# A rebuilt two-layer diffusion kernel: folded Fourier branch, gates inside the values, all token tiles ahead of the modulation tiles

## What was changed

- Start: the token tiles are all loaded and transformed (first step in plain fp32, no high and low parts) and transposed; then TensorE multiplies the sixteen modulation tiles in fp32 with a 32-column operand into four groups of PSUM rows, and a small product adds the groups up. Nothing else of the layer starts before that.
- The keys of head 2 come first, with the reduction index outermost; its values carry the 16 gate columns (272 instead of 256). The second transform step runs between its value tiles in plain fp32, its result is spilled and read back later.
- The Fourier mixing moves behind keys, values and z_b. The channel transform uses the symmetry of cosine and sine: columns c and 256 - c of the weights are added and subtracted on VectorE (`fold`), so each group needs one real and one imaginary projection of 128 channels, plus one shared tile for the middle channels.
- Keys and values share two sets of buffers: the first two heads computed (2 and 3) are spilled and read back before their use.
- All 32 later modulation tiles are summed on VectorE during keys and values.
- In the heads ScalarE takes the exponential straight from the gate row with a bias; VectorE prepares only the 46 diagonal columns of each chunk.

The core of the diff:

```diff
+KV_ORDER = (2, 3, 0, 1)
 def weight_tiles():
-    t = [("wu", m) for m in range(KB)] + [("gates",)]
-    for h in range(HEADS):
-        t += [("k", 2 * h), ("k", 2 * h + 1), ("v", h, 0), ("v", h, 1)]
+    t = []
+    for h in KV_ORDER:
+        t += [("k", 2 * h), ("k", 2 * h + 1)]
+        t += [("vg", h, i) for i in range(3)] if h == FIRST else [("v", h, i) for i in range(2)]
     t += [("zb", m) for m in range(KB)]
+    t += [("e",)] + [(n, g) for g in range(GROUPS) for n in ("wa", "wb")]
...
             # SyncE
-            for i, blocks in enumerate((0, 1, 1, 2, 2, 2, 2, 0)):
-
-                spill(i)
-                for n in range(blocks):
-                    load_ada(more + n)
-                more += blocks
+            load_x(0)
+            sp.dma_start(tab1[:], tab1_in).then_inc(c_tab1, 16)
+            for i in range(1, NCH):
+                load_x(i)
+            for n in range(2 * KB):
+                load_ada(n)
...
             # TensorE
+            def ada_block(n):
+
+                k, rows = n % KB, bank[6 + n // KB]
+                pe.wait_ge(ada_landed[n], 16)
                 for half in range(2):
-                    ins = pe.matmul(rows[0:2, half, :], c_silu[:, :, n], ada_buf[n % NB_ADA][:, half * 512:half * 512 + 512],
-                                    start=(n == 0), stop=(n == KB - 1))
+                    to = 32 * (2 * (k % 2) + half)
+                    ins = pe.matmul(rows[to:to + 32, :], c_pad[:, k, :], ada_buf[n][:, half * 512:half * 512 + 512],
+                                    start=(k < 2), stop=(k >= KB - 2))
                 ins.then_inc(ada_used, 1)
...
-                if i == 4:
-                    pe.wait_ge(silu_c, 1)
-                if 4 <= i < NCX:
-                    ada_block(i - 4, ps[3])
-            for n in range(NCX - 4, KB):
-                ada_block(n, ps[3])
+                transposed(pair, x_raw[i], P).then_inc(RT.done, 1)
+            pe.wait_ge(pad_set, 1)
+            for n in range(2 * KB):
+                ada_block(n)
+                if n == KB:
+                    turn_rows(0)
+            turn_rows(1)
...
+            first_keys()
+            for n in range(len(VG_FROM)):
+                second_step(n)
+                first_values(n)
+            second_step(FG - 1)
...
+                elif job[0] == "wu":
+                    g, f = job[1:]
+                    ins = project(pair[:, 0, 0:NW], (("wa", "wb")[f], g),
+                                  (lambda k: xh_hi[:, k, f, :], lambda k: xh_lo[:, k, f, :]))
+                else:
+                    g = job[1]
+                    RA.read(pe, ("cf", g))
+                    for f in range(2):
+                        RA.read(pe, ("wu", g, f))
+                    for m in range(2):
+                        c = slice(m * P, (m + 1) * P)
+                        for f in range(2):
+                            ins = three(pair[:, m, 0:NW], cf_hi[g % 2][:, f, c], cf_lo[g % 2][:, f, c], u_hi[g % 2][:, f, :],
+                                        u_lo[g % 2][:, f, :], f == 0, f == 1)
...
             # ScalarE
+            def exponentials(h, j):
+
+                n = h * NCH + j
+                buf = p_buf[n % PB]
+                if n >= PB:
+                    act.wait_ge(pv_done, n - PB + 1)
+                    act.wait_ge(p_added, n - PB + 1)
+                for d, (a, b, at_) in enumerate(ranges(j)):
+                    if j >= NCC and d == 0:
+                        a, at_ = a + DIAG, at_ + DIAG
+                    elif j >= NCC:
+                        b -= DIAG
+                    if b > a:
+                        ins = act.activation(buf[:, at_:at_ + b - a], g_bc[:, d, a:b], ACT.Exp, scale=-1.0,
+                                             bias=cols[:, 0, j, HEADS * d + h:HEADS * d + h + 1])
...
             # VectorE
+            def fold(g):
+                a, b = (w_raw[SLOT[TI[(n, g)]]] for n in ("wa", "wb"))
+                for n in ("wa", "wb"):
+                    dve.wait_ge(w_landed[SLOT[TI[(n, g)]]], 16 * LOADS[TI[(n, g)]])
+                dve.tensor_tensor(a[:], a[:], b[:], ALU.add)
+                dve.drain()
+                dve.scalar_tensor_tensor(b[:], b[:], -2.0, a[:], ALU.mult, ALU.add).then_inc(w_folded, 1)
...
-            def exponent(h, j):
+            def diagonal(h, j):
...
-                for d, (a, b, at_) in enumerate(ranges(j)):
-                    dst, src = p_buf[n % PB][:, at_:at_ + b - a], g_bc[:, d, a:b]
+                a = DIAG * (j - NCC)
+                for d in range(2):
+                    dve.scalar_tensor_tensor(p_buf[n % PB][:, d * NW:d * NW + DIAG], g_bc[:, d, a:a + DIAG],
+                                             cols[:, 0, j, HEADS * d + h:HEADS * d + h + 1], mkd[:, d, :], ALU.subtract, ALU.max)
...
-                    if j in MORE_AT[h]:
-                        ada_more(more)
-                        more += 1
```

More of the change, by code:

```diff
@@ L147, in program @@
     LOADS = [b // RING + 1 for b in range(len(TILES))]
+    FOLDED = [t[0] in ("wa", "wb") for t in TILES]
+    LOWS = [sum(not f for f in FOLDED[:b + 1]) for b in range(len(TILES))]
     LATE = late_tiles()
@@ new lines, in program @@
+        k_t = [k_all[h % 2] for h in range(HEADS)]
+        v_tok = [v_all[h % 2] for h in range(HEADS)]
+        r = Region(KVB, W1)
+        x_raw = [r(f"x_raw{i}", [P, D]) for i in range(NCH)]
+        r = Region(W1, W2)
+        v_raw = [r(f"v_raw{i}", [P, D]) for i in range(3)]
+        xh_t = [r(f"xh_t{i}", [P, 256, C4]) for i in range(2)]
+        sq_junk = r("sq_junk", [P, D])
+        c_pad = r("c_pad", [P, KB, 32])
+        r = Region(W2, END)
+        tab1 = r("tab1", [P, FB // 2, DFT_M])
@@ L288, in program @@
[L288 to L296, removed]
+        G_AT = r.at
+        g_rows = r("g_rows", [64, 2, NW], F32R)
+        row_of = r("row_of", [64, 2 * HEADS], F32R)
@@ new lines, in program @@
+        jobs_a += [("rows",)]
+        jobs_a += [("zb", 0), ("mod2", 2), ("g1",)] + [("zb", i) for i in range(1, GROUPS)]
+        jobs_f = [("cf", 0), ("cf", 1), ("e",)]
+        for g in range(GROUPS):
+            jobs_f += [("wu", g, 0), ("wu", g, 1)]
+            jobs_f += [("yb", g - 1)] if g else []
+            jobs_f += [("cf", g + 1)] if 0 < g < GROUPS - 1 else []
+        jobs_f += [("yb", GROUPS - 1)]
+        jobs_a += jobs_f
+        RA = Ring("pair", sem, [ps[(i - len(jobs_a)) % 4][:] for i in range(4)], jobs_a)
@@ L541, in load, with load_to @@
                 sp.dma_start(w_raw[SLOT[b]][:], tiles[b]).then_inc(w_landed[SLOT[b]], 16)
+            def load_to(b):
+                for n in range(loaded[0], b + 1):
+                    load(TILES[n])
+                loaded[0] = b + 1
             def load_late(i):
@@ new lines, in _ @@
+            sp.dma_start(mkd[:], mkd_in).then_inc(c_sel, 16)
+            sp.dma_start(msel[:], msel_in).then_inc(c_sel, 16)
+            sp.dma_start(inval[:], inval_in.partition_broadcast(2 * HEADS)).then_inc(c_sel, 16)
+            load_to(TI[("k", K_ORDER[2])])
+            for g in range(FG):
+                spill_xh(g)
+                if g + 3 < FG:
+                    load_spilled(g + 3)
+            load_to(TI[("v", SECOND, 1)])
+            more_to(2)
+            load_to(TI[("k", K_ORDER[4])])
@@ new lines, in _ @@
+            more_to(4)
+            load_to(TI[("k", K_ORDER[5])])
+            more_to(8)
+            load_to(TI[("v", KV_ORDER[2], 1)])
+            sp.dma_start(wmask[:], wmask_in.partition_broadcast(P)).then_inc(c_sel, 16)
+            sp.wait_ge(kv_spilled[1], 32)
+            for n in range(NWT):
+                sp.dma_start(win_raw[n][0:WT, :], win_tok[n]).then_inc(x_landed[n], 16)
+            more_to(10)
+            load_to(TI[("k", K_ORDER[6])])
+            more_to(12)
+            load_to(TI[("k", K_ORDER[7])])
@@ L739, in _ @@
-            assert more == len(ada_later)
-            for i in range(late, RING_LATE):
+            RP.wait(sp, ("za", KB - 1))
+            load_to(len(TILES) - 1)
+            sp.wait_ge(y_done, HEADS)
+            sp.dma_start(cmask[:], cmask_in.partition_broadcast(P)).then_inc(c_cm, 16)
+            sp.dma_start(inv[:], inv_in.rearrange("g n -> (g n)").partition_broadcast(P)).then_inc(c_cm, 16)
+            sp.wait_ge(g1_spilled, 16)
+            sp.dma_start(g1_bc[:], g1_dram[:].partition_broadcast(P)).then_inc(c_g1, 16)
@@ L741, in _ @@
+            sp.wait_ge(y_low, KB)
+            sp.wait_ge(yf_low, KB)
+            for i in range(RING_LATE):
                 load_late(i)
[L742 to L744 removed]
+            RE.wait(sp, ("wo", KB - 1))
             sp.dma_start(f_g[:], fg_in.partition_broadcast(P)).then_inc(c_last, 16)
@@ L1168, in _ @@
                 ins.then_inc(RE.done, 1)
-            for half in range(2):
-                dst = RE.take(pe, ("g1", half))
-                pe.wait_ge(acc_done, 4)
-                pe.matmul(dst, ones[:], acc2[1][:, half * 512:half * 512 + 512], start=True, stop=True
```

(124 more changed lines are left out.)

1544 lines of the change are left out of this document (668 added, 876 removed).

## What the kernel has to compute

```python
# layer 0
mod_x = silu(c) @ ada_w[0] + ada_b[0]          # shift, scale, gate; the same from c_ctx for the context
hx = rmsnorm(x, norm_g[0]) * (1 + scale) + shift
p = hx @ win_even                              # q k v o z_a u_b z_b gates
qk = silu(short_conv(p[..., :2 * D_A], conv_qk))
h = mlstm_bidir(q, k, v, gates)                # forward and backward, starting from the context's state
h = sigmoid(o) * h;  h = h * rsqrt(mean(h * h) + EPS)
y_a = h * head_g * silu(z_a)
y = fft2(u_b.reshape(T, 4, 256), axes=(token, channel), norm='ortho').real
y_b = einsum('tgc,gcd->tgd', y, fourier_w) * silu(z_b)
x = x + gate_x * (concat(y_a, y_b) @ wout_even)
# layer 1
h = rmsnorm(x, norm_g[1]) * (1 + scale) + shift
u, z = split(h @ win_odd)
y = pool_w(box_mean(u, windows 2, 4, 8, 16) - u) * scale * silu(z)
x = x + gate_x * (y @ wout_odd)
return rmsnorm(x, final_g)
```

## The kernel as it stood

| | us |
|---|---|
| median of 2 runs | 1008.87 (1004.42 to 1013.32) |
| profiled execution | 1008.9 |
| span of its slowest core | 1007.3 (others 996.1 to 1006.2) |
| PE busy | 889.8 (88%) |
| PE weight load busy | 765.4 (76%) |
| VectorE busy | 524.1 (52%) |
| ScalarE busy | 313.6 (31%) |
| GpSimd busy | 291.1 (29%) |
| moved by DMA | 125.47 MB, mean 125 GB/s |

### Profiler output for the unedited kernel

One profiled execution on the slowest core, in us unless ns is written; L12 is line 12 of the kernel. 1 busy time (PEld: TensorE's weight loads), 2 busy tenths in 40 slices (PEclk: granted clock), 3 DMA queues, 4 the chain that ended last, 5 costly groups with the idle time before them and its releaser, 6 DMA issues.

```text
span 1007.3 us, 13668 instructions; the slowest of 8 cores (996.1 to 1007.3 us)
## 1 busy us (share of the span) xinstructions
PE 889.8 (88%) x5034; PEld 765.4 (76%) x5034; DVE 524.1 (52%) x612; ACT 313.6 (31%) x413; POOL 291.1 (29%) x180
## 2 busy tenths in 40 slices
PE   3562989999989999999999899898897897789996
PEld 2320679999889898999999587586694697769963
DVE  4420674442676513605023777777688764468102
ACT  7511542332311252222136317145155131221001
POOL 2300252222100305313163724726516432400000
PEclk9786669999989999999999999899999998989998
DMA  7352822212321114231646014223223259949850
GB/s 238 126 155 86 264 80 56 86 57 79 120 84 42 48 61 129 54 79 41 246 139 185 22 43 147 63 84 127 62 91 137 67 164 257 323 147 295 291 188 21
DMA packets 44249, 125.47 MB, mean 125 GB/s; under 512 B 11720, under 2 KB 15688, under 8 KB 43928
## 3 DMA queue, kind: packets, MB, share of 16 engines
q1 hardware_dynamic: 35288, 119.82, 37.2%
q10 hardware_dynamic: 8896, 4.78, 1.8%
HBM read 114.76 MB, written 9.83 MB: 124 GB/s over the span
## 4 chain that ended last, share of the span: by engine, by line
PE 58%; DVE 14%; DMA 8%; SPq 5%; DVEq 5%; ACT 5%; issue 4%; POOL 1%; ACTq 0%; POOLq 0%
PE ps L827 13%; PE ps L828 13%; PE ps L829 13%; PE ps L1197 6%; DMA ada<-in_ada_w 4%; DVE acc L1597 4%; PE ps L1105 3%; SPq L577 3%; PE ps L1227 3%; DMA st_scratch<-st 2%; SPq L585 2%; DVEq L1929 2%; PE ps L916 2%; PE ps L1112 1%; PE ps L1210 1%
## 5 line engine op out<-in xcount | busy, mean ns | idle before, releaser
L460 POOL TENSOR_TENSOR w_lo<-w_raw,w_hi 128x1024 fp32r<-128x1024 f32 x73 | 181.3, 2488 | 366.0 <-ACT w_hi L1244 361.9
L1105 PE MATMUL ps<-p_buf,v_tok 128*128 128x368 f32 (+7 forms) x320 | 80.7, 401 | 25.2 <-DVEq L2004 24.8
L1105 PEld LDWEIGHTS ps<-p_buf,v_tok 128*128 128x128 f32 x320 | 56.2, 202 | 55.6 <-issue 41.4
L1244 ACT ACTIVATE w_hi<-w_raw 128x1024 fp32r<-128x1024 f32 x73 | 75.8, 1052 | 52.6 <-DMA w_raw<-in_tiles 40.5
L827 PE MATMUL ps<-w_hi,h_hi 128*128 128x256 f32 x320 | 91.5, 286 | 0.0
L828 PE MATMUL ps<-w_lo,h_hi 128*128 128x256 f32 x320 | 91.1, 285 | 0.0
L829 PE MATMUL ps<-w_hi,h_lo 128*128 128x256 f32 x320 | 91.1, 285 | 0.0
L827 PE MATMUL ps<-hw,w_hi 128*128 128x368 f32 (+1 forms) x256 | 88.4, 345 | 0.6 <-issue 0.5
L828 PE MATMUL ps<-hw,w_hi 128*128 128x368 f32 (+1 forms) x256 | 85.9, 335 | 0.0
L829 PE MATMUL ps<-hw,w_lo 128*128 128x368 f32 (+1 forms) x256 | 85.7, 335 | 0.0
L827 PE MATMUL ps<-h_hi,w_hi 128*128 128x512 f32 (+1 forms) x216 | 76.7, 355 | 0.4 <-DVEq L1763 0.4
(11 more groups left out here) (276 smaller groups left out, 1900.7 us busy)
## 6 DMA issues: line engine op xcount, KB each, us to landing
w_raw<-in_tiles SPq DMA_DIRECT2D x73, 512.0 KB, 3.8
w_two<-in_tiles SPq DMA_DIRECT2D x28, 1024.0 KB, 5.5
ada<-in_ada_w SPq DMA_DIRECT2D x32, 512.0 KB, 4.6
ada_buf<-in_ada_w SPq DMA_DIRECT2D x16, 512.0 KB, 16.1
x_raw<-in_x_tok SPq DMA_DIRECT2D x8, 512.0 KB, 11.9
hw<-hw_scratch SPq DMA_DIRECT2D x2, 1600.0 KB, 7.7
st_scratch<-st SPq DMA_DIRECT2D x16, 184.0 KB
v_raw<-st_scratch SPq DMA_DIRECT2D x5, 512.0 KB, 6.9
```

The costliest lines, as they stand in the source:

```text
L460: return eng.tensor_tensor(w_lo[s][:], w_raw[s][:], w_hi[s][:].bitcast(F32), ALU.subtract).then_inc(w_low, 1)
L1105: ins = pe.matmul(ps[2 + d][:, m, a:b], v_tok[h][:, j, m * P:(m + 1) * P], p_buf[n % PB][:, at_:at_ + b - a], start=(j == 0), stop=(j == N ...
L1244: act.activation(w_hi[SLOT[n]][:], w_raw[SLOT[n]][:], ACT.Copy).then_inc(w_high, 1)
```

## Expected

TensorE was taken as the limit almost everywhere except the first 144 us, around the heads and in the output projection. 1007 - 46 - 58 + 14 - 27 - 10 = 880 us, plus 5 for new waits: 885 us, range 850 to 930.

## On the chip

The edit saved 13.0% of the run time.

The changed kernel takes 877.67 us (median of 11 runs, 875.6 to 880.71), against 1009.37 us for the kernel before (median of 10 runs): a ratio of 0.870, 95% interval 0.8681 to 0.872, or 131 us less. The profiled execution has a span of 876.4 us on its slowest core, core 4. On some chips a few cores ran at a lower granted clock in some executions and took longer; comparisons leave those executions out, except for the spills of 48 rows, where every execution of both kernels had it and the undisturbed cores alone give nearly the same ratio (960 against 1002 us on average).

What follows compares the result with a forecast made beforehand.

Steps and rivals of the forecast that it cites:

- Fourier stage: 144 to 255 us: symmetry folding and gates moved into the values cut 622 TensorE instructions to about 296, 58 us saved.
- Head, forecast 46 us saved: Start up to the first projection, 144 us before: first keys were to start near 98 us, 46 us saved.
- the term for the modulation products: In the new head: 27 us of TensorE for modulation, estimated from 0.43 us per 512-column fp32 pass.
- the forecast's allowance for the lower clock: In the new head: transform 14, transposing 9 and modulation 27 us become about 62 us at the lower clock.
- The rest of TensorE's work in the head: In the new head: 14 us of transform and 9 us of transposing, before the lower clock is allowed for.
- the time without TensorE work: In the new head: 8 us until data comes, 15 us of waits, 13 us of modulating.
- The second transform step off the way: Spilled transform no longer delays the first projections (20 us of waits before); its second step goes into keys and values.
- Keys and values, forecast 14 us lost: 250 us stage takes in the second transform step, sixteen more columns and transposes: 14 us lost.
- 5 us for new waits: Added to the total because all 32 later modulation tiles sit between the key convolutions on VectorE.
- Heads and output projection, forecast 27 and 10 us saved: Heads: VectorE loses most exponent work and the modulation products, 27 us; output projection no longer shares loads and VectorE, 10.

## Review

### Why the prediction was right in its total and wrong in two of its terms

The prediction was 885 us, the time 877.7, from 1009.4. No single cause makes the 131 us. The two largest are of about one size. One is the halved work of the Fourier stage: the stage without its gates fell from 92.1 to 54.1 us, and issuing all but a shared tile of it twice brought the kernel from 0.870 of the time before to 0.9136, 44 us. The other is a detail that the prediction did not see, the spills of the first transform step padded from 46 to 48 rows: that padding alone in the kernel before gave 0.9613, 39 us.

- **Fourier stage, forecast 58 us saved: right, 56.** 622 instructions were to become 296; there are 298, in 54.1 us with TensorE busy for 51.7. Issued twice they take 98.3 us, with TensorE busy all the time. Of the 56 us, 38 are the Fourier work itself and 18 the gates, whose 72 instructions went into the values (that split is read from the trace, not run alone).
- **Head, forecast 46 us saved: the direction right, the term too small; it lost 72.** The new head was forecast at 98 us and lasted 72.8. The step that failed is the term for the modulation products, 27 us with one pass behind the other, or some 33 us after the forecast's allowance for the lower clock (an estimate: its share of 50 us, scaled to 62). Their 64 passes take 11.1 us of TensorE, because their 32-column operands go to four groups of PSUM rows and overlap. At full granted clock 24 passes took 3.6 us, and 28 passes across all 128 columns 12.3 us, 2.9 times as long each; two-column operands that all went to the same rows, as in the kernel before, took 0.45 us per pass, so it is the groups and not the narrow operand. With 128 columns the first key product came 16 us later and the kernel took 12.6 us longer. The Trainium skill says of this in "TensorEngine Tiling (Array Packing)", Key Properties, that different tiles can load weights and multiply in parallel, and its Theoretical Speedup allows up to 4 for 32 columns; by those passes the trace gives 2.9. The rest of TensorE's work in the head took 31.5 us, where 29 were forecast, and the time without TensorE work was 30 us, where 36 were; no run takes these apart.
- **Why the old head was long: waits named rightly, their cause missed.** The prediction put 20 us down to the second transform step and 18 us to modulation tiles, and meant to win them by the new order. Both stood behind slow spills. Each spill wrote 46 rows; while nothing but the last of them was in flight the chip moved 49 GB/s at 12.0% of sixteen engines, and the last took 21.7 us to land. With 48 rows it took 7.9 us, and the head of the otherwise unchanged kernel shrank from 143.6 to 102.3 us on the same core; TensorE's waits for modulation tiles (18 us) were gone, that for the second step fell from 20 to 5.9 us. The Trainium skill gives the rule in "DMA: Bandwidth & Descriptors", under "Why a DMA increments its semaphore by 16 and not by 1": a transfer goes over the largest number of engines up to 16 that divides its outermost sizes, so 2 for 46 and 16 for 48. The trace agrees for 46 rows: 1.9 engines busy. For 48 rows no stretch has a spill alone in flight; the DMA share rose from 0.61 and 0.37 to 0.96 and 0.95 in the stretches from 15 to 45 us.
- **The second transform step off the way: the prediction counted it as saved in the head and paid for in keys and values. Right, but it is worth nothing in sum that the runs can tell.** Put back ahead of the keys, it moved the first key product from 73 to 96 us and took 18 us off keys and values; the kernel took 0.872 of the time before (0.8672 to 0.8768), against 0.870.
- **Keys and values, forecast 14 us lost: too small, 33.** The second transform step alone is 18 us. The step that failed is that the spills of keys and values were given no cost: without them keys and values took 257.2 us instead of 273.0, and the kernel 0.8565 of the time before. They make two stalls of TensorE. The load of the window tokens waits for the spill of the values out of its buffer, 14.9 and 14.1 us one behind the other, and TensorE stood 9.5 us (3.9 us without the spills). An earlier spill slows the spill of the transformed tokens beside it, 10.7 us to land instead of 3.7, and TensorE stood 6.6 us for the gates behind it (not at all without the spills). The prediction allowed 5 us for new waits and looked for them at the modulation products on VectorE. Those wait 34.8 us for their loads, but neither of the two long stalls of TensorE ends with one of them.
- **Heads and output projection, forecast 27 and 10 us saved: right together, 37 forecast and 42.5 measured.** With the later modulation products left out of the kernel before, the heads lost 15.1 of the 29.1 us and the output projection 9.7 of 13.4, so these products are half of the one and most of the other. That the exponent work makes up the other half of the heads fits VectorE's busy time there (190 us before, 174 without the products, 145 in the changed kernel), but is only argued.
- **Order of token and modulation tiles.** Transfers run nearly all through the head (291 GB/s at a share of 0.94), and it ends with the work behind the last tile to land. With the modulation tiles first the first key product came at 79.1 us instead of 72.8 and the kernel took 0.877: ScalarE needs some 3.5 us per token tile, modulation passes 0.2 us each. The order chosen is worth 7 us.
- **Two readings of the slow old head fell on the way.** Spills issued between modulation loads, put back into the changed kernel, cost nothing that can be told from noise (0.8733, interval 0.871 to 0.8757, first key product at 73.9 us), and loads freed from the spills in the kernel before gained nothing (Fourier stage at 149.2 us instead of 144.8). The order of the queues did not matter in either run; the shape of the spill did.

The parts were measured in different surroundings and do not add up exactly: padding gave 41 us of the old head, the column groups 16 and the moved step 23 of the new one, together more than the 72 that the head lost. The total came out 7 us off partly by luck: the head was forecast 26 us too long and keys and values 19 us too short, and the two nearly cancelled.

### What to carry to other kernels

Where TensorE is busy all through a stage, count its instructions before and after: that term was right to 2 us, and work added on VectorE beside it cost at most the 2 us in which TensorE did not work. Where a stage waits for transfers, look at the DMA share while transfers of one kind are alone in flight: a long landing at a share of 0.12 means that few engines carry them, and two rows of padding, from 46 to 48, were worth more here than any reordering that was run. Moving a step off the way gains only if nothing else then has to carry it, a buffer shared between a spill and a load puts both transfers on the chain, and a spill also slows the transfers that run beside it.

### What the runs showed of the hardware

- Spills of 46 rows of 4 KB kept about two of sixteen DMA engines busy (49 GB/s, 12.0%), though several were in flight, and the last took 21.7 us to land; with 48 rows the last took 7.9 us. Moving the spills to another queue left the 21 us as they were.
- At a granted clock of 1.00, 24 fp32 passes of 512 columns with 32-column operands in four groups of PSUM rows took 3.6 us, and 28 with 128-column operands 12.3 us. Two-column operands into one and the same group took 0.45 us per pass, no less than 128 columns.
- A spill of 0.5 MB took 10.7 us to land beside two transfers of 1.3 MB, and 3.7 us without them.
- After 8.5 us in which TensorE stood idle ahead of the first key product, its clock was granted at 0.65 on average from 72 to 82 us and at 1.00 after that, as the stretches of the changed kernel show; the split products (one of three instructions each) of 512 columns followed each other every 0.43 us at the lower level (1.2 GHz) until 79 us, and every 0.23 us at the upper one (2.4 GHz) from there on.

```profile
72.00:82.00 10.00, 9.18 (x32) 7.62 (x33) 9.34 (x12) 4.16 (x4) 0.00 (x0) 0.65 0.00 0
82.00:105.00 23.00, 23.00 (x127) 19.84 (x127) 14.23 (x14) 7.03 (x7) 5.22 (x2) 1.00 0.09 25
```
